# Sums of squares in the projection stage of an encoder block: one fp32 product, or two single-pass products on a rounded part and its remainder

## The chip, the cores and the metric

One Trainium2 chip, one core of it. The metric is the device time of one execution of the whole kernel, in microseconds (us); lower is better. Engines are named as the profile names them: PE (TensorE, matrix products; PEld is its weight load), DVE (VectorE), ACT (ScalarE), POOL (GpSimd) and SP (SyncE, which issues most of the transfers).

## What is computed

An encoder layer over 2048 + 256 tokens of width 1024: an RMSNorm, one input projection, two token mixers beside each other (a gated convolution and a bidirectional gated delta rule with 4 heads), an output projection, a mixture of 32 experts, and a last norm. The part that the change touches is what follows the projection:

```python
def l2norm(x):
    return x * lax.rsqrt(jnp.sum(x * x, axis=-1, keepdims=True) + EPS)

proj = h @ w_in
y = b_gate * depthwise_conv_centred(c_gate * h, conv_w)
y = rmsnorm(y.reshape(bn, t, 8, 64), norm_g.reshape(8, 64))
qkv = jax.nn.silu(depthwise_conv_centred(qkv, conv_w))
q, k, v = jnp.split(qkv, [DN_QK, 2 * DN_QK], axis=-1)
q = l2norm(q.reshape(bn, t, 4, 128)) * 128 ** -0.5
k = l2norm(k.reshape(bn, t, 4, 128))
```

So the gated convolution's output is normed over groups of 64 channels, q and k over the 128 channels of a head.

## The kernel before, in words

The stages run one after the other: normalise, project, decays, delta, output, route, experts, combine. Only `project` computes something in another way after the change.

In `project` channels lie on the 128 partitions and tokens along the columns. A loop of four iterations goes through four groups of 128 channels (one head of q, k, v and z, and a quarter of the gated convolution's b, c and h). In each group there are seven jobs, `c h b q z k v`, and each job goes through six chunks of tokens: five of 409 or 410 columns and a last one of 256, the short sequence. A job on a chunk is `product`: 24 single-pass products (8 slices of the contraction, times high x high, high x low and low x high, where high and low are the rounded part and the remainder of an fp32 value) into one of six PSUM banks.

Every engine has its instructions in an order written out by hand, and waits on semaphores.

- PE, per group: for each chunk `c`, `h`, the sum of (b, chunk - 1), `b`; then for each chunk `q`, the sum of (q, chunk - 1) (for chunk 0 that of b's last chunk), `z`; then for each chunk `k`, the sum of (k, chunk - 1) (for chunk 0 that of q's last), `v`; then the sum of k's last chunk, and back to the loop's start.
- A sum (`sums`, L468) is one fp32 product of a constant matrix with the squares, into one of two banks: `ones` (128 x 128) adds up all channels for q and k, `group` (two blocks of 64) adds up the channels of a norm group for b. It waits for `squared`.
- ACT: moves products out of PSUM (`to_raw` L503, `to_side` L515 and L520), takes silus (`silu`, L526), the square that a sum waits for (`square`, L534) and the root of the sum (`roots`, L542).
- DVE: the gates of b (L589, L611), the three steps of each convolution (`conv`: L599, L601, L603) and the norm (`norm`: reciprocal L618, multiply L621 or L623). In the k loop a chunk is convolution of k, norm of (k, chunk - 1), convolution of v.
- POOL splits each next weight tile into its rounded part (L427) and remainder (L429). SP loads those tiles (L357) and stores the results (L374 and L366) in one order, so that a load can stand behind a store that waits.

`masks` (POOL, in the normalise stage) builds the constant matrices.

Of the kernel before, what the change touches and what calls it, by code (L numbers as in the profile page):

```python
# [29 lines left out]
P = 128  # L30
# [103 lines left out]
def masks(pool, k, set0, sel):  # L134

    fills = [(k["ones"], 1.0), (k["tri"], 1.0), (k["neg"], 0.0), (k["lower"], 1.0), (k["group"], 1.0), (k["lvl"], 0.0)]
# [5 lines left out]
    halves = k["group"][:, :].rearrange("p (b r) -> p b r", b=2)  # L142
# [3 lines left out]
    pool.affine_select(out=halves, in_=halves, compare_op=ALU.is_ge, fill=0.0, base=63,  # L146
                       pattern=[[64, 2], [0, 64]], channel_multiplier=-1)
# [9 lines left out]
    pool.wait_ge(sel, len(levels) + 1)  # L157
# [126 lines left out]
def project(nc, k, dram, hT, feat, ab_rows):  # L284
# [9 lines left out]
    with ExitStack() as ctx:  # L294
# [6 lines left out]
        sq, nrm = b.sb("squares", [P, CW]), b.sb("norms", [P, CW])  # L301
# [8 lines left out]
        w_high, chain, convolved, silued, squared, inverted, normed, begun, cleared, ab_set = (b.sem(n) for n in  # L310
            "w_high conv_taps convolved silued squared inverted normed splits_begun zero_cleared ab_set".split())
# [11 lines left out]
        def item(j, c):  # L323
            return {"b": c, "q": NC + c, "k": 2 * NC + 2 * c, "v": 2 * NC + 2 * c + 1}[j]

# [120 lines left out]
        def _(pe):  # L446
# [45 lines left out]
        def _(act):  # L492
# [35 lines left out]
            def square(j, c, g):  # L528
                cols, o = geometry(c)[3], out[item(j, c) % 4]
# [4 lines left out]
                act.activation(sq[:, 0:cols], o[:, 0:cols], ACT.Square).then_inc(squared, 1)  # L534
# [37 lines left out]
        def _(dve):  # L572
            dve.memset(zero[:, :], 0.0).then_inc(cleared, 1)
# [38 lines left out]

            def norm(j, c, g):
# [12 lines left out]
            with dve.Fori(0, G) as g:  # L626
                for c in range(NC):
                    gate_h(c, g)
# [4 lines left out]
                for c in range(NC):  # L633
                    conv("q", c, g)
                    norm(*(("q", c - 1) if c else ("b", NC - 1)), g)
                for c in range(NC):
                    conv("k", c, g)
                    norm(*(("k", c - 1) if c else ("q", NC - 1)), g)
                    conv("v", c, g)
                norm("k", NC - 1, g)  # L640


def decays(nc, k, ab_rows, gates, O):
# [3 lines left out]
    with ExitStack() as ctx:  # L647
# [22 lines left out]
        def _(pe):  # L670
# [5 lines left out]
            for d in range(2):  # L676
                pe.matmul(pg[d][:, 0], k["tri"][:, d, :], gg[:, d], start=True, stop=True, skip_group_check=True)
                m = pe.matmul(pg[d][:, 1], k["ones"][:, :], gg[:, d], start=False, stop=True, skip_group_check=True)
# [47 lines left out]
def delta(nc, k, gates, feat, O):  # L726
# [12 lines left out]
    with ExitStack() as ctx:  # L739
# [123 lines left out]
        def _(pe):  # L863
# [10 lines left out]
            def products(a, r, n):  # L874

                for d, v, e in lanes:
                    q, kk, vv = (lambda h, o=o: v["in"][:, o * HEADS + h, :] for o in range(3))
                    if n == 0:
# [3 lines left out]
                        pe.matmul(v["A"][0][:, :, :], k["ones"][:, :], v["dg"][:, :, :], start=True, stop=True).then_inc(e["gsum"], 1)  # L882
# [437 lines left out]
def route(nc, k, lg, gate, slot, table, idx):  # L1320
# [3 lines left out]
    with ExitStack() as ctx:  # L1324
# [57 lines left out]
        def _(pe):  # L1382
            pe.wait_ge(both_set, 1)
            for h in range(2):
                pe.matmul(rank[h][:, :, :], k["lower"][:, :], both[:, h * H:(h + 1) * H, :], start=True, stop=True)
                m = pe.matmul(tot[h][:, :, :], k["ones"][:, :], both[:, h * H:(h + 1) * H, :], start=True, stop=True)
# [514 lines left out]
def encoder(nc, dram, y):  # L1901
    with ExitStack() as ctx:
# [11 lines left out]
        k["ones"], k["lower"], lg = u.sb("ones", [P, P]), u.sb("lower", [P, P]), u.sb("lg", [P, NT, NG + NE])  # L1914
        with ExitStack() as mixers:
            m = Bufs(nc, mixers)
            k.update({
                "group": m.sb("group", [P, P]), "tri": m.sb("tri", [P, 2, P]), "neg": m.sb("neg", [P, 2, P]),
# [5 lines left out]
            with ExitStack() as c2:  # L1924
# [6 lines left out]
                with nc.cleanup_on_exit():  # L1931
                    project(nc, k, dram, hT, feat, ab_rows)
# [57 lines left out]
```

## Time and profile before

| what | value |
| --- | --- |
| median of 3 runs | 3273.41 us (3271.73 to 3274.8) |
| the profiled execution, its span | 3280.3 us |
| PE busy | 2858.0 us (87%) |
| DVE busy | 2044.5 us (62%) |
| ACT busy | 974.9 us (30%) |
| POOL busy | 1239.3 us (38%) |
| the fp32 sums, by the fp32 product's records | 144 (two for each of 72 sums) |

The span is from the first to the last instruction of one profiled execution; no time of that execution beside its span is given. The profile's chain of waits that ended last lies in the last stage, `combine`, so the projection is read by its stretch of time: tables of busy time by window, and the timeline of each engine in it. A row of a timeline gives start, duration, engine, line, operation, what is written and read, shapes, and in brackets how long the engine was idle just before and what ended that.

### The profile page before, as it was taken

Reading aid. Unit: us, or ns where it says so; the run is one execution under the profiler, and the core shown is the slowest. Engines: PE = TensorE matmul, PEld = TensorE weight load, DVE = VectorE, ACT = ScalarE, POOL = GpSimd, SP = SyncE. Lnnn points to the kernel's source line nnn. Section 1 sums busy time; section 2 is a strip of 40 time slices with the busy share of each in tenths; the row PEclk is TensorE's granted clock in tenths of the full one; section 3 lists DMA queues with packets and bytes.
Section 4 is the critical chain, followed back from the end, with each engine's and each line's share of the span. In section 5 each row is a group of like instructions: output and inputs, shape, how many; then the busy total and the mean of one; then the engine's idle time right before and its main releaser. Section 6 shows DMA issues by size and latency. Waiting matters only on the chain. (4 is left out here: it accounts for less than half of the span.)

```text
span 3280.3 us, 48264 instructions
## 1 busy us (share of the span) xinstructions
PE 2858.0 (87%) x16338; PEld 2528.5 (77%) x16339; DVE 2044.5 (62%) x2266; ACT 974.9 (30%) x1814; POOL 1239.3 (38%) x929
## 2 busy tenths in 40 slices
PE   5999999999879999999997997497899999999940
PEld 4998989989758888888886886376777788778730
DVE  5464564645446766666673333879768567877836
ACT  5152341524422222222222221122223222223223
POOL 3010111001056666556662221443445445434434
PEclk6999999999989999999998998699999999999975
DMA  4011111111111110111104442489476566767649
GB/s 148 32 56 36 52 61 37 55 35 54 33 42 39 38 32 26 38 38 38 39 20 137 153 138 93 155 300 348 174 261 260 214 249 238 270 221 273 246 151 342
DMA packets 223030, 424.40 MB, mean 129 GB/s; under 512 B 14465, under 2 KB 103649, under 8 KB 222818
## 3 DMA queue, kind: packets, MB, share of 16 engines
q1 hardware_dynamic: 201984, 340.35, 29.7%
q0 software_dynamic: 13328, 55.06, 4.6%
q10 hardware_dynamic: 7634, 27.79, 2.1%
q8 instruction: 63, 1.03, 0.1%
q14 instruction: 21, 0.17, 0.0%
HBM read 343.31 MB, written 87.18 MB: 131 GB/s over the span
## 5 line engine op out<-in xcount | busy, mean ns | idle before, releaser
L450 PE MATMUL project_proj<-hT_high,project_w_high 128*128 128x412 f32 (+3 forms) x1392 | 496.5, 357 | 28.5 <-issue 10.9
L450 PE MATMUL project_proj<-hT_low,project_w_high 128*128 128x412 f32 (+3 forms) x1392 | 474.8, 341 | 0.0
L450 PE MATMUL project_proj<-hT_high,project_w_low 128*128 128x412 f32 (+3 forms) x1392 | 474.8, 341 | 0.0
L817 POOL TENSOR_TENSOR delta_M<-delta_lt,lvl 128x512 f32<-128x512 f32 x252 | 331.9, 1358 | 58.5 <-DVE delta_lt L1031 58.5
L1584 DVE TENSOR_TENSOR experts_w_low<-experts_w_whole,experts_w_high 128x2048 fp32r<-128x2048 f32 x128 | 349.3, 2729 | 4.4
L1678 PE MATMUL experts_h<-experts_w_high,experts_xT_high 128*128 x848 | 338.0, 399 | 12.0 <-POOL experts_xT_low L1628 7.8
L1678 PE MATMUL experts_h<-experts_w_low,experts_xT_high 128*128 x848 | 337.6, 398 | 0.0
L1678 PE MATMUL experts_h<-experts_w_high,experts_xT_low 128*128 x848 | 336.0, 396 | 0.0
L450 PEld LDWEIGHTS project_proj<-hT_high,project_w_high 128*128 128x128 f32 (+1 forms) x1392 | 261.3, 188 | 45.6 <-issue 31.9
L1582 DVE CAST experts_w_high<-experts_w_whole 128x2048 fp32r<-128x2048 f32 x128 | 190.8, 1491 | 169.2 <-DMA experts_w_whole<-in_w_dram 169.1
L866 PE MATMUL delta_prep<-delta_Tm,delta_M 128*128 128x128 f32 x1728 | 245.0, 288 | 49.8 <-DVE delta_qkT L1045 40.0
L427 POOL CAST project_w_high<-project_w_whole 128x1024 fp32r<-128x1024 f32 x28 | 30.5, 1088 | 644.0 <-DMA project_w_whole<-in_w_tiles_dram 644.0
L450 PEld LDWEIGHTS project_proj<-hT_low,project_w_high 128*128 128x128 f32 (+1 forms) x1392 | 261.4, 188 | 14.4 <-issue 9.8
L1052 DVE TENSOR_TENSOR delta_R<-delta_R,delta_prep 128x512 f32<-128x512 f32 x216 | 145.8, 675 | 199.8 <-PE delta_prep L866 199.8
L866 PEld LDWEIGHTS delta_prep<-delta_Tm,delta_M 128*128 128x128 f32 x1728 | 214.8, 196 | 70.1 <-DVE delta_Tm L1038 62.1
L450 PEld LDWEIGHTS project_proj<-hT_high,project_w_low 128*128 128x128 f32 (+1 forms) x1392 | 260.9, 187 | 5.2 <-issue 0.7
L858 ACT ACTIVATE delta_X<-delta_prep 128x512 f32<-128x512 f32 x216 | 129.0, 597 | 444.3 <-PE delta_prep L866 444.3
L1699 PE MATMUL experts_ye<-experts_w_high,experts_gT_high 128*128 128x512 f32 x424 | 179.1, 422 | 65.7 <-DVE experts_w_low L1598 53.5
L1618 POOL COPY experts_ix<-idx 128x1 int32 (+1 forms) x55 | 31.8, 577 | 540.4 <-PE experts_xg_turned L1671 534.3
L866 PE MATMUL delta_prep<-delta_R,delta_X 128*128 128x128 f32 x1728 | 223.7, 284 | 0.0
L866 PEld LDWEIGHTS delta_prep<-delta_R,delta_X 128*128 128x128 f32 x1728 | 215.3, 198 | 0.0
L1678 PEld LDWEIGHTS experts_h<-experts_w_high,experts_xT_high 128*128 128x128 f32 x848 | 160.3, 189 | 51.2 <-issue 14.1
(270 smaller groups left out, 5727.5 us busy)
## 6 DMA issues: line engine op xcount, KB each, us to landing
experts_w_whole<-in_w_dram SPq DMA_DIRECT2D x128, 1024.0 KB, 10.5
experts_w_whole<-in_w_dram SPq DMA_DIRECT2D x32, 2048.0 KB, 18.4
delta_qkv<-feat SPq DMA_DIRECT2D x36, 768.0 KB, 4.7
y_rows<-experts_yout ACTq DMA_DIRECT2D x53, 512.0 KB
project_w_whole<-in_w_tiles_dram SPq DMA_DIRECT2D x28, 512.0 KB, 3.7
feat<-project_out SPq DMA_DIRECT2D x48, 205.0 KB, 1.9
normalise_x<-in_x_dram SPq DMA_DIRECT2D x18, 512.0 KB, 3.3
output_xres<-in_x_dram SPq DMA_DIRECT2D x18, 512.0 KB, 5.7
```

What stands on the lines that cost most here:

```text
L427: pool.tensor_copy(high[s][:, :, :], whole[s][:, :, :]).then_inc(w_high, 1)
L450: r = pe.matmul(dst, w[s][:, kt, 0:m], x[:, kt, lo:hi], start=kt == 0 and i == 0, stop=kt == KD - 1 and i == 2)
L817: pool.tensor_tensor(v["M"][:, l], v["lt"][:, :, :], bcast(k["lvl"][:, d, l, :], HEADS, 1), ALU.mult).then_inc(e["M_set"], 1)
L858: act.activation(v["X"][:, :, :], v["A"][1][:, :, :], ACT.Copy).then_inc(e["X_set"], 1)
L866: m = pe.matmul(out[:, h], lhsT(h), rhs(h), start=start and h == 0, stop=stop, skip_group_check=True)
L1052: dve.tensor_tensor(v["R"][r][:, :, :], v["R"][r][:, :, :], v["A"][0][:, :, :], ALU.subtract).then_inc(e["R_set"], 1)
L1582: dve.tensor_copy(high, loaded).then_inc(e["w_high_set"], 1)
L1584: m = dve.tensor_tensor(low, loaded, high.bitcast(F32), ALU.subtract)
L1618: pool.tensor_copy(ix[p][:, :], idx[:, bass.ds(blk, 1)]).then_inc(e["ix_set"], 1)
L1678: m = pe.matmul(out[:, :], x[p][:, kt, :], w, start=kt == 0 and i == 0, stop=kt == KD - 1 and i == 2)
L1699: m = pe.matmul(Y[n][:, :], g[:, c, :], w, start=c == 0 and i == 0, stop=c == FF // P - 1 and i == 2)
```

## The change

The square is taken twice on ACT, once as fp32 (`squares_whole`) and once rounded into fp32r (`squares_high`). DVE subtracts the rounded one from the first, in place, into `squares_low`. The sum is then two single-pass products, of `squares_high` and of `squares_low`, added up in PSUM. `ones` and `group` become fp32r; POOL fills `lower` first and copies it into both. Other users of `ones` read it as fp32. The norms take over the memory of `lg`, the router's logits, which is used later. Column counts of squares and sums are rounded up to even, and DVE clears the four output buffers once, so that the odd column is defined.

```diff
     halves = k["lower"][:, :].rearrange("p (b r) -> p b r", b=2)
...
+    pool.tensor_copy(k["group"][:, :], k["lower"][:, :]).then_inc(sel, 1)
+    pool.wait_ge(sel, 3)
+    pool.memset(k["lower"][:, :], 1.0).then_inc(set0, 1)
+    pool.wait_ge(set0, n + 1)
+    pool.tensor_copy(k["ones"][:, :], k["lower"][:, :])
...
-        sq, nrm = b.sb("squares", [P, CW]), b.sb("norms", [P, CW])
+        (sq,), (sq_low,) = over(nc, b, ("squares",), [P, CW])
+        sq_high, nrm = b.sb("squares_high", [P, CW], F32R), lg[:, :, :].rearrange("p t c -> p (t c)")
...
             def sums(j, c, g):
-                n, cols = norm_no(j, c), geometry(c)[3]
-                pe.wait_ge(squared, g * NORMS + (n + 1))
+                n, cols = norm_no(j, c), even(geometry(c)[3])
+                pe.wait_ge(sq_split, g * NORMS + (n + 1))
                 pe.wait_ge(nfree[n % 2], g * (NORMS // 2) + (n // 2 + 1))
                 weights = k["group"] if j == "b" else k["ones"]
-                pe.matmul(nbank[n % 2][:, 0:cols], weights[:, :], sq[:, 0:cols], start=True, stop=True).then_inc(nready[n % 2], 1)
+                pe.matmul(nbank[n % 2][:, 0:cols], weights[:, :], sq_high[:, 0:cols], start=True, stop=False)
+                pe.matmul(nbank[n % 2][:, 0:cols], weights[:, :], sq_low[:, 0:cols], start=False, stop=True).then_inc(nready[n % 2], 1)
...
             def square(j, c, g):
-                cols, o = geometry(c)[3], out[item(j, c) % 4]
+                cols, o = even(geometry(c)[3]), out[item(j, c) % 4]
...
-                act.activation(sq[:, 0:cols], o[:, 0:cols], ACT.Square).then_inc(squared, 1)
+                act.activation(sq[:, 0:cols], o[:, 0:cols], ACT.Square)
+                act.activation(sq_high[:, 0:cols], o[:, 0:cols], ACT.Square).then_inc(squared, 1)
...
         def _(dve):
+            for o in out:
+                dve.memset(o[:, :], 0.0)
...
+            def split_squares(j, c, g):
+                n, cols = norm_no(j, c), even(geometry(c)[3])
+                dve.wait_ge(squared, g * NORMS + (n + 1))
+                dve.tensor_tensor(sq_low[:, 0:cols], sq[:, 0:cols], sq_high[:, 0:cols].bitcast(F32), ALU.subtract).then_inc(sq_split, 1)
...
                 for c in range(NC):
+                    if c:
+                        split_squares("b", c - 1, g)
                     gate_h(c, g)
...
                 for c in range(NC):
+                    split_squares(*(("q", c - 1) if c else ("b", NC - 1)), g)
                     conv("q", c, g)
                     norm(*(("q", c - 1) if c else ("b", NC - 1)), g)
                 for c in range(NC):
+                    split_squares(*(("k", c - 1) if c else ("q", NC - 1)), g)
                     conv("k", c, g)
                     norm(*(("k", c - 1) if c else ("q", NC - 1)), g)
                     conv("v", c, g)
+                split_squares("k", NC - 1, g)
                 norm("k", NC - 1, g)
```

On DVE, at the start of the k loop (the norm of q's last chunk, the convolution of v's chunk 0 into `out1`, then that of k's chunk 1), the order before:

```order
L618 RECIPROCAL project_norms<-project_norms 128x256
L623 TENSOR_TENSOR project_out3<-project_out3,project_norms 128x256
L599 TENSOR_SCALAR project_out1<-project_raw1,cw_qkv 128x409
L601 SCALAR_TENSOR_TENSOR project_out1<-project_raw1,cw_qkv,project_out1 128x409
L603 SCALAR_TENSOR_TENSOR project_out1<-project_raw1,cw_qkv,project_out1 128x409
L599 TENSOR_SCALAR project_out2<-project_raw0,cw_qkv 128x410
L601 SCALAR_TENSOR_TENSOR project_out2<-project_raw0,cw_qkv,project_out2 128x410
```

And now:

```order
L638 RECIPROCAL lg<-lg 128x256
L643 TENSOR_TENSOR project_out3<-project_out3,lg 128x256
L614 TENSOR_SCALAR project_out1<-project_raw1,cw_qkv 128x409
L616 SCALAR_TENSOR_TENSOR project_out1<-project_raw1,cw_qkv,project_out1 128x409
L618 SCALAR_TENSOR_TENSOR project_out1<-project_raw1,cw_qkv,project_out1 128x409
L631 TENSOR_TENSOR project_squares_low<-project_squares_whole,project_squares_high 128x410
L614 TENSOR_SCALAR project_out2<-project_raw0,cw_qkv 128x410
L616 SCALAR_TENSOR_TENSOR project_out2<-project_raw0,cw_qkv,project_out2 128x410
```

The subtraction for (k, 0), L631, stands behind all three steps of v's convolution; before, nothing that a sum waits for stood there. At the group's end it is the same with (k, 5). On ACT, in the q loop, the order before is:

```order
L526 ACTIVATE project_out2<-project_out2 128x409
L534 ACTIVATE project_squares<-project_out2 128x409
L503 ACTIVATE project_raw1<-project_proj2 128x412
L542 ACT_TABLE_LOAD
L542 ACTIVATE project_norms<-project_nsum0,eps128 128x409
```

And now:

```order
L538 ACTIVATE project_out2<-project_out2 128x409
L546 ACTIVATE project_squares_whole<-project_out2 128x410
L547 ACTIVATE project_squares_high<-project_out2 128x410
L515 ACTIVATE project_raw1<-project_proj2 128x412
L555 ACT_TABLE_LOAD
L555 ACTIVATE lg<-project_nsum0,eps128 128x409
```

The second square stands right behind the first, ahead of the next chunk's move out of PSUM.

## Rows read from the trace of the kernel before

**Rows 1.** Busy time by window: length, busy of PE, PEld, DVE, ACT, POOL, clock, DMA.

```profile
72.00:908.00 836.00, 799.47 (x4320) 759.28 (x4320) 444.18 (x495) 298.46 (x486) 97.06 (x57) 0.97 0.13 45
```

**Rows 2.** Waits, 72 to 908 us: total us, times, longest.

```profile
PE project_nsum L468 <- ACT project_squares L534: 16.2, 15, 2.7
```

**Rows 3.** Timeline of PE about the sum of (q, 1), group 0.

```profile
180.30 0.36 PE L450 MATMUL project_proj<-hT_high,project_w_low 128*128 128x412 f32 x1
...
181.37 0.35 PE L450 MATMUL project_proj<-hT_low,project_w_high 128*128 128x412 f32 x1
```

**Rows 4.** Timeline of PE and ACT before the sums of (q, 4) and (b, 5).

```profile
207.72 0.28 PE L450 MATMUL project_proj<-hT_low,project_w_high 128*128 128x256 f32 x1
207.84 0.28 PE L450 MATMUL project_proj<-hT_high,project_w_low 128*128 128x256 f32 x1
208.28 0.95 PE L468 MATMUL project_nsum<-project_squares,ones 128*128 128x409 f32 x2 [0.17 <-ACT project_squares L534]
...
160.72 0.42 ACT L534 ACTIVATE project_squares<-project_out 128x256 f32<-128x256 f32 x1 [7.42 <-DVE project_out L611]
161.18 0.48 PE L468 MATMUL project_nsum<-project_squares,group 128*128 128x256 f32 x1 [1.27 <-ACT project_squares L534]
```

**Rows 5.** Timeline of ACT: the square of (k, 4) and the silu of (v, 4).

```profile
262.83 0.55 ACT L534 ACTIVATE project_squares<-project_out 128x409 f32<-128x409 f32 x1
263.28 0.53 ACT L526 ACTIVATE project_out<-project_out 128x409 f32<-128x409 f32 x1
```

**Rows 6.** Timelines of DVE, POOL and PE at the end of group 0.

```profile
269.23 0.59 DVE L623 TENSOR_TENSOR project_out<-project_out,project_norms 128x409 f32<-128x409 f32 x1
...
272.72 0.48 DVE L603 SCALAR_TENSOR_TENSOR project_out<-project_raw,cw_qkv,project_out 128x256 f32<-128x256 f32 x1
...
269.40 2.61 POOL L429 TENSOR_TENSOR project_w_low<-project_w_whole,project_w_high 128x1024 fp32r<-128x1024 f32 x1
...
269.96 1.22 PE L468 MATMUL project_nsum<-project_squares,ones 128*128 128x256 f32 x2 [2.65 <-ACT project_squares L534]
```

**Rows 7.** Timelines of ACT and PEld: squares and sums of (q, 2) and (k, 2).

```profile
188.24 0.55 ACT L534 ACTIVATE project_squares<-project_out 128x410 f32<-128x410 f32 x1
190.03 0.19 PEld L468 LDWEIGHTS project_nsum<-project_squares,ones 128*128 128x128 f32 x1
...
243.51 0.55 ACT L534 ACTIVATE project_squares<-project_out 128x410 f32<-128x410 f32 x1
245.15 0.37 PEld L468 LDWEIGHTS project_nsum<-project_squares,ones 128*128 128x128 f32 x2
```

**Rows 8.** Timelines of POOL, DVE and PEld at (k, 0): group 0, then group 2.

```profile
225.18 2.60 POOL L429 TENSOR_TENSOR project_w_low<-project_w_whole,project_w_high 128x1024 fp32r<-128x1024 f32 x1
225.69 2.54 DVE L603 SCALAR_TENSOR_TENSOR project_out<-project_raw,cw_qkv,project_out 128x409 f32<-128x409 f32 x1
225.65 0.19 PEld L468 LDWEIGHTS project_nsum<-project_squares,ones 128*128 128x128 f32 x1
...
627.06 2.54 DVE L603 SCALAR_TENSOR_TENSOR project_out<-project_raw,cw_qkv,project_out 128x409 f32<-128x409 f32 x1
626.47 0.19 PEld L468 LDWEIGHTS project_nsum<-project_squares,ones 128*128 128x128 f32 x1
```

**Rows 9.** Timelines of DVE and ACT at the end of group 3.

```profile
871.11 0.35 DVE L599 TENSOR_SCALAR project_out<-project_raw,cw_qkv 128x256 f32<-128x256 f32 x1
...
872.01 0.48 DVE L603 SCALAR_TENSOR_TENSOR project_out<-project_raw,cw_qkv,project_out 128x256 f32<-128x256 f32 x1
...
872.96 1.28 ACT L542 ACT_TABLE_LOAD   x1
```

**Rows 10.** Busy time by window, columns of rows 1.

```profile
274.62:280.10 5.48, 5.48 (x16) 5.33 (x17) 3.96 (x3) 0.81 (x2) 3.41 (x2) 0.50 0.11 32
...
159.57:161.18 1.61, 0.34 (x2) 0.00 (x1) 1.11 (x2) 0.47 (x3) 0.33 (x1) 1.00 0.00 0
```

**Rows 11.** DMA queues, 270.9 to 273.2 us: packets, MB, share of 16 engines.

```profile
q8 instruction: 1, 0.02, 5.1%
```

More of the change, by code:

```diff
@@ L134, in masks @@
 def masks(pool, k, set0, sel):
-    fills = [(k["ones"], 1.0), (k["tri"], 1.0), (k["neg"], 0.0), (k["lower"], 1.0), (k["group"], 1.0), (k["lvl"], 0.0)]
+    fills = [(k["tri"], 1.0), (k["neg"], 0.0), (k["lower"], 1.0), (k["lvl"], 0.0)]
     for buf, v in fills:
@@ L140, in masks @@
     pool.wait_ge(set0, n)
-    halves = k["group"][:, :].rearrange("p (b r) -> p b r", b=2)
+    halves = k["lower"][:, :].rearrange("p (b r) -> p b r", b=2)
     pool.affine_select(out=halves, in_=halves, compare_op=ALU.is_ge, fill=0.0, base=0,
@@ L146, in masks @@
     pool.affine_select(out=halves, in_=halves, compare_op=ALU.is_ge, fill=0.0, base=63,
-                       pattern=[[64, 2], [0, 64]], channel_multiplier=-1)
+                       pattern=[[64, 2], [0, 64]], channel_multiplier=-1).then_inc(sel, 1)
+    pool.wait_ge(sel, 2)
+    pool.tensor_copy(k["group"][:, :], k["lower"][:, :]).then_inc(sel, 1)
[3 more added lines that the diff above has]
+    pool.tensor_copy(k["ones"][:, :], k["lower"][:, :])
+    n += 1
     levels = [(1 << l, d, k["lvl"][:, d, l, :].rearrange("p (b h r) -> p b h r", h=2, r=1 << l)[:, :, 1 - d, :])
@@ L156, in masks @@
                            pattern=[[-2 * s, P // (2 * s)], [0, s]], channel_multiplier=1).then_inc(sel, 1)
-    pool.wait_ge(sel, len(levels) + 1)
+    pool.wait_ge(sel, len(levels) + 3)
     for s, d, v in levels:
@@ L281, in _, with project @@
             masks(pool, k, filled, selected)
-def project(nc, k, dram, hT, feat, ab_rows):
+def project(nc, k, dram, hT, feat, ab_rows, lg):
     with ExitStack() as ctx:
@@ L309, in project @@
         stored, side_stored = sems("stored", 4), sems("side_stored", 2)
-        w_high, chain, convolved, silued, squared, inverted, normed, begun, cleared, ab_set = (b.sem(n) for n in
-            "w_high conv_taps convolved silued squared inverted normed splits_begun zero_cleared ab_set".split())
+        w_high, chain, convolved, silued, squared, sq_split, inverted, normed, begun, cleared, ab_set = (b.sem(n) for n in
+            "w_high conv_taps convolved silued squared squares_split inverted normed splits_begun zero_cleared ab_set".split())
         block = ctx.enter_context(nc.Block())
@@ L324, in item, with even @@
             return {"b": c, "q": NC + c, "k": 2 * NC + 2 * c, "v": 2 * NC + 2 * c + 1}[j]
+        def even(n):
+            return n + n % 2
         def norm_no(j, c):
@@ L677, in _ @@
                 pe.matmul(pg[d][:, 0], k["tri"][:, d, :], gg[:, d], start=True, stop=True, skip_group_check=True)
-                m = pe.matmul(pg[d][:, 1], k["ones"][:, :], gg[:, d], start=False, stop=True, skip_group_check=True)
+                m = pe.matmul(pg[d][:, 1], k["ones"][:, :].bitcast(F32), gg[:, d], start=False, stop=True, skip_group_check=True)
             m.then_inc(sums, 1)
@@ L881, in products @@
                         pe.wait_ge(e["gsum_in"], a + 1)
-                        pe.matmul(v["A"][0][:, :, :], k["ones"][:, :], v["dg"][:, :, :], start=True, stop=True).then_inc(e["gsum"], 1)
+                        pe.matmul(v["A"][0][:, :, :], k["ones"][:, :].bitcast(F32), v["dg"][:, :, :], start=True, stop=True).then_inc(e["gsum"], 1)
                     elif n == 1:
@@ L1385, in _ @@
                 pe.matmul(rank[h][:, :, :], k["lower"][:, :], both[:, h * H:(h + 1) * H, :], start=True, stop=True)
-                m = pe.matmul(tot[h][:, :, :], k["ones"][:, :], both[:, h * H:(h + 1) * H, :], start=True, stop=True)
+                m = pe.matmul(tot[h][:, :, :], k["ones"][:, :].bitcast(F32), both[:, h * H:(h + 1) * H, :], start=True, stop=True)
             m.then_inc(pe_s, 1)
@@ L1913, in encoder @@
         u = Bufs(nc, until_routed)
-        k["ones"], k["lower"], lg = u.sb("ones", [P, P]), u.sb("lower", [P, P]), u.sb("lg", [P, NT, NG + NE])
+        k["ones"], k["lower"], lg = u.sb("ones", [P, P], F32R), u.sb("lower", [P, P]), u.sb("lg", [P, NT, NG + NE])
         with ExitStack() as mixers:
@@ L1917, in encoder @@
             k.update({
-                "group": m.sb("group", [P, P]), "tri": m.sb("tri", [P, 2, P]), "neg": m.sb("neg", [P, 2, P]),
+                "group": m.sb("group", [P, P], F32R), "tri": m.sb("tri", [P, 2, P]), "neg": m.sb("neg", [P, 2, P]),
                 "lvl": m.sb("lvl", [P, 2, LEVELS, P]),
@@ L1931, in encoder @@
                 with nc.cleanup_on_exit():
-                    project(nc, k, dram, hT, feat, ab_rows)
+                    project(nc, k, dram, hT, feat, ab_rows, lg)
             gates = m.sb("gates", [P, 2, NT, 5 * HEADS])
```

## The prediction, before the changed kernel ran

> **What bounds the kernel now.** The table by stage comes first [rows 1]: from 72 to 908 us, the projection, TensorE (PE) is busy for 799.5 of 836 us at 0.97 of its full clock. So a microsecond that PE saves or loses there is one of the whole kernel; VectorE (DVE, 444 us) and ScalarE (ACT, 298 us) matter only where PE waits for them. The waits of the stage [rows 2] say where: PE waited 15 times, 16.2 us in all, for ACT's squares before a sum, thus at 15 of 72 sums. I write (k,4) for the sum of job k, chunk 4; chunks 0 to 4 have 409 or 410 columns, chunk 5 has 256. In the timeline the 15 are (q,4), (k,4) and (k,5) of all four groups and (b,5) of groups 0, 2 and 3. Times below are of group 0 unless said otherwise.
>
> **What the cheaper product saves.** At 412 columns PE starts a single-pass product every 0.19 us. Without a sum the second product after that of 180.30 would start two steps later, at 180.68; with the fp32 sum between it starts at 181.37 [rows 3], so the sum costs 0.69 us. Two single-pass products of this width are two steps, 0.38: 0.31 us saved. At 256 columns a step is 0.12 (207.72 to 207.84) [rows 4]; 0.69 in proportion is 0.43, less two steps 0.19 saved. In all 60 x 0.31 + 12 x 0.19 = **20.9 us**, if nothing comes late.
>
> **What it adds before each sum.** A second square on ACT: a square and the next independent instruction start 0.45 apart (262.83, 263.28) [rows 5], so the second ends 0.45 after the first. Then a subtraction on DVE: a tensor-tensor of 409 columns takes 0.59 [rows 6]. The trace has no DVE step that waits for a square; PE starts 0.04 after one that it waited for (160.72 + 0.42 to 161.18) [rows 4], and I take that for DVE too. PE's own wake-up is in the old chain already. The chain grows by 0.45 + 0.04 + 0.59 = **1.08 us**, and at 256 columns by some 0.8, in the proportion of the squares' 0.42 to 0.55.
>
> Cover: the square of (q,2) ended at 188.79 and the sum's weight load began at 190.03, 1.24 us later; at (k,2) 244.06 and 245.15, 1.09 [rows 7]; the b sums have a whole job more between. Against a need of 1.08 and the wake-up, 1.12, that is enough for b and q and about even for k. I cost (b,0) to (b,4), (q,0) to (q,3) and the like at nothing; if the chain is longer by 0.2, some 28 sums lose 0.2 each, 5.6 us.
>
> **Where PE waits already, all of it is lost.** (q,4) and (k,4) stand behind a short job: its last product starts at 207.84, and the sum not 0.12 later but at 208.28 [rows 4]. 4 groups x 2 x 1.08 = 8.6 us lost. (b,5) waits 1.27 us [rows 4], because DVE's gate comes late; it loses 0.8, and the 0.31 won at (b,4) just ahead goes into the same wait: 3 x 1.11. Group 1, which doesn't wait there today, I count half. Together 3.9.
>
> **Where the subtraction queues on DVE.** DVE executes in order, and in the k loop the subtraction for (k,c) stands behind the whole convolution of (v,c). For c = 0 in groups 0 to 2 that convolution runs beside GpSimd's splitting of the next weights: its last step takes 2.54 us, from 225.69 to 228.23, while GpSimd's subtraction runs from 225.18 to 227.78 [rows 8]. Nothing on PE waited for it: the sum's weight load began at 225.65. Now it can begin at 228.23 + 0.04 + 0.59 + 0.04 = 228.90, a hole of **3.25 us**. Group 1 repeats these figures; group 2 gives 629.60 + 0.67 - 626.47 = 3.80 [rows 8]. With the 0.19 of (q,5), won just ahead and swallowed three times, 10.9 us. Group 3 splits no next weights and has none of this. (k,1) is covered again, since DVE catches up in the hole.
>
> (k,5) comes last in a group, behind (v,5). Today the multiply of the norm starts at 269.23, just ahead of GpSimd's subtraction of 269.40 to 272.01; the convolution behind it ends at 273.20, and the sum, which doesn't ask for it, goes at 269.96 [rows 6]. Now (k,4) is 1.08 late and 0.31 shorter, so the multiply would start at 270.0; GpSimd's subtraction, whose load is issued behind the silu of (v,4) that the second square delays by 0.45, runs until about 272.4, and I expect the multiply to be held to its end like the step of rows 8, to 272.5. A free convolution of 256 columns takes 1.38 (871.11 to 872.49) [rows 9], subtraction and wake-ups 0.5: the sum goes at 274.4, 4.4 late, of which 0.77 is (k,4)'s own. Left are 3.6 x 3 = 10.9 us. The pause at the loop's end, up to 274.62 [rows 10], doesn't hide it: the packet of instructions fetched in that pause falls between 270.9 and 273.2, behind the sum [rows 11]. In group 3 ACT reaches the last square root at 872.96, held by the silu of (v,5) [rows 9]; the sum's result now comes about 0.75 after that, and its 0.19 saves nothing: 0.9.
>
> **What costs nothing.** GpSimd's two or three more small mask instructions lie in the normalise stage, where it afterwards waits for the first weights. DVE's four clears of the output buffers run while PE still waits for those weights. The norms in the router's buffer and the odd column rounded up change no size that a row could tell.
>
> **The clock.** Behind the hole at a group's end the granted clock is 0.50 of full, 1.2 GHz, and 16 products fill 5.48 us, 0.34 each instead of 0.19; in the 1.6 us hole before (b,5) it stayed at 1.00 [rows 10]. The new holes of 3.3 us lie between. Each may cost nothing, or up to 5.48 x (1 - 0.19/0.34) = 2.4 us; I take 1.0, 3.0 in all, since the hole is nearer in length to the short one.
>
> **Sum.** Saved 20.9; lost 8.6 + 3.9 + 10.9 + 10.9 + 0.9 = 35.2, and 3.0 by the clock: **17.3 us slower**. The profiled execution spans 3280.3 us, so about 3297.6 there; the median of the runs is 3273.41, 0.2% less, and 3273.4 + 17.3 = **3290.7 us** is my figure. Without the clock's loss and with half of (k,5)'s term it is +9, with the full clock loss and thin covers +27: 3282 to 3300.
>
> **Rivals.** *Faster.* The holes before (k,0), (k,5) and (b,5) exist only where DVE meets GpSimd's splitting. SP issues the loads in turn with stores; if they land elsewhere, the 10.9 of (k,0) and the 3.9 of (b,5) go with today's three waits of 1.27, and (k,5) loses about 1 in a group. Lost are then 8.6 + 3 + 0.9 = 12.5, won 20.9 + 3.8: 12 us faster, 3261. It decides by whether (v,0) ends before 224.9, 3.3 us earlier. For it speaks that the loads' times hang on semaphores that the change moves; against it, that three groups show the same 2.54 us.
>
> *About no change.* Half of the collisions vanish, or the clock stays and DVE sends its remainder earlier: +3 to +7, about 3279.
>
> *The subtraction itself is caught.* A DVE step beside GpSimd's subtraction lasts until that ends, 2.54 us [rows 8]. If the new step meets it once more in each of three groups, 3 x (2.54 - 0.59) = 6 us: 3297; with thin covers too, 3302. The Trainium skill, "SBUF — State Buffer", Who interferes with whom, states that a DVE instruction with two SBUF inputs contends with a GpSimd instruction that reads SBUF; the new subtraction is of that kind, and rows 8 agree for another step of that kind.
>
> *It doesn't do what it says.* If a single-pass product with these weights costs half an fp32 sum, nothing is saved: 17.3 + 20.9 gives 3312.
>
> **Chances.** Forecast 0.70, faster rival 0.06, no change 0.13, subtraction caught 0.08, no saving 0.03. A difference of 0.2%, 6.5 us, is what a measurement of this kernel can tell from none. Faster 0.06, same 0.14, slower 0.80. The range leaves out the faster rival, the no-saving case and a little at each end: 3277 to 3302.
>
> **What would show it.** A free sum should put the second product after it 0.76 behind the one before it, not 1.07. PE's waits before sums should grow from 16.2 to about 50 us, ended by DVE's subtraction; three holes of over 3 us should stand before (k,0) in groups 0 to 2, none in group 3, and the hole before (k,5) should pass 6 us in groups 0 to 2. A time below 3280 without those holes would mean that the collisions moved; waits above 0.2 at (q,0) to (q,3), that I took the chain too short.

## The result and the profile after

| kernel | median of its runs | ratio to before (95% interval) |
| --- | --- | --- |
| before | 3273.27 us (3271.73 to 3274.8) | |
| the change | 3298.16 us (3288.84 to 3303.82) | 1.0073 (1.0054 to 1.0093) |
| the change, run again | 3291.99 us (3290.38 to 3300.66) | 1.0068 (1.0054 to 1.0082) |

The change makes the kernel 0.7% slower: 24.9 us by the first medians, 18.7 by the second (before was then 3273.32). The forecast was 3290.7, with a range of 3277 to 3302; the first median lies 7.5 above the forecast, the second 1.3.

The profiled execution says less at first sight: its span is 3287.2, only 6.9 us above the 3280.3 of before. So the time has to be taken by stage. A stage's length here is from its first to its last instruction in the trace:

| us | projection | all after it |
| --- | --- | --- |
| before | 842.5 | 2372.0 |
| before, run again | 839.3 | 2359.1 |
| the change | 858.1 | 2363.5 |
| the change, run again | 857.0 | 2366.5 |

The projection is 15.6 us longer (17.7 in the second pair). The stages after it compute the same thing in both kernels, and differ by 13 us between two executions of the same kernel; that moves a single span by nearly as much as the change does. Only the profiled executions have a trace, and those of the change (3288.84 and 3290.38) were the fastest of its runs, so how the medians' difference divides among the stages is not shown.

The page of the changed kernel, part 1 (busy time, share, instructions): PE has less work by 21 us in the whole span, DVE and ACT have 41 and 30 us more.

```profile
PE 2836.9 (86%) x16338; PEld 2524.6 (77%) x16339; DVE 2085.7 (63%) x2342; ACT 1005.1 (31%) x1886; POOL 1240.2 (38%) x930
```

Where PE's gain went stands in the waits of the changed kernel from 72 to 925 us (total, times, longest). The row of before [rows 2] had 16.2 us and named ACT's square; now DVE's subtraction ends them, and further ones count at the weight load.

```profile
PE project_nsum L479 <- DVE project_squares_low L631: 50.3, 19, 6.9
PEld project_nsum L479 <- DVE project_squares_low L631: 33.4, 8, 7.1
PEld project_nsum L479 <- issue: 21.7, 11, 3.4
```

These rows overlap, since a load and its product wait for the same thing. Counted once for each sum, as the hole before its weight load, that is the time by which the load starts later than one step behind the load ahead of it (the trace's own idle times are within 0.1 of these), PE stood still 20.5 us in before and **56.4** in the change (17.2 and 54.9 in the second pair):

| hole before the sum, us, groups 0 to 3 | before | the change |
| --- | --- | --- |
| (b,5) | 1.61, 0, 1.73, 1.59 | 2.83, 1.48, 1.48, 2.93 |
| (q,4) | 0.44 each | 1.49 each |
| (k,0) | 0 | 3.40, 3.38, 3.24, 0.01 |
| (k,4) | 0.53 each | 1.57 each |
| (k,5) | 2.93 each | 6.46, 6.96, 7.13, 4.46 |

Now the places themselves, in timelines of the changed kernel. A free sum, PE about (q,1), answers to [rows 3]: the second product after the sum starts 0.75 behind the one before the sum (178.92 to 179.67) where it was 1.07, so this free sum is cheaper by 0.32 us (0.30 to 0.32 at the other sums of this width, 0.19 at 256 columns, by the same reading).

```profile
178.92 0.36 PE L461 MATMUL project_proj<-hT_high,project_w_low 128*128 128x412 f32 x1
179.12 0.34 PE L479 MATMUL project_nsum<-project_squares_high,ones 128*128 128x410 f32 x1
...
179.67 0.35 PE L461 MATMUL project_proj<-hT_low,project_w_high 128*128 128x412 f32 x1
```

The longer chain, ACT and DVE at (k,4). The second square starts 0.45 behind the first, and the subtraction 0.03 behind its end and takes 0.59:

```profile
264.58 0.55 ACT L546 ACTIVATE project_squares_whole<-project_out 128x410 f32<-128x410 f32 x1
265.03 0.53 ACT L547 ACTIVATE project_squares_high<-project_out 128x410 fp32r<-128x410 f32 x1
...
265.59 0.59 DVE L631 TENSOR_TENSOR project_squares_low<-project_squares_whole,project_squares_high 128x410 fp32r<-128x410 f32 x1 [0.75 <-ACT project_squares_high L547]
```

(k,0) of group 0 answers to [rows 8]. Its squares are done at 223.11 (222.58 + 0.53). The subtraction stands behind the convolution of (v,0), whose last step lasts as long as GpSimd's, so it starts at 226.54, and PE's load comes 3.40 us late. The trace writes "issue" there; what came last is the subtraction, ended at 227.11.

```profile
222.58 0.53 ACT L547 ACTIVATE project_squares_high<-project_out 128x410 fp32r<-128x410 f32 x1
223.62 2.56 POOL L440 TENSOR_TENSOR project_w_low<-project_w_whole,project_w_high 128x1024 fp32r<-128x1024 f32 x1
224.12 2.50 DVE L618 SCALAR_TENSOR_TENSOR project_out<-project_raw,cw_qkv,project_out 128x409 f32<-128x409 f32 x1
226.54 0.57 DVE L631 TENSOR_TENSOR project_squares_low<-project_squares_whole,project_squares_high 128x410 fp32r<-128x410 f32 x1
227.24 0.19 PEld L479 LDWEIGHTS project_nsum<-project_squares_high,ones 128*128 128x128 f32 x1 [3.40 <-issue]
```

The end of group 0 answers to [rows 6]. The multiply of the norm, which took 0.59 before, is caught by GpSimd's subtraction and lasts 2.58; the convolution of (v,5) and the subtraction follow, and the sum goes at 275.99, where before it went at 269.96.

```profile
271.51 2.34 POOL L440 TENSOR_TENSOR project_w_low<-project_w_whole,project_w_high 128x1024 fp32r<-128x1024 f32 x1
271.72 2.58 DVE L643 TENSOR_TENSOR project_out<-project_out,lg 128x409 f32<-128x409 f32 x1
...
275.51 0.42 DVE L631 TENSOR_TENSOR project_squares_low<-project_squares_whole,project_squares_high 128x256 fp32r<-128x256 f32 x1
...
275.99 0.58 PE L479 MATMUL project_nsum<-project_squares_high,ones 128*128 128x256 f32 x1 [6.19 <-DVE project_squares_low L631]
```

### The profile page after: what moved, and what is told of

The parts are those of the page before. It is cut to its first block and busy times, and to the rows that moved or that the text cites. A ratio compares the mean times of both kernels' runs of the same rounds, so it can differ in the third digit from the quotient of the medians.

```text
span 3287.2 us, 48413 instructions
## 1 busy us (share of the span) xinstructions
PE 2836.9 (86%) x16338; PEld 2524.6 (77%) x16339; DVE 2085.7 (63%) x2342; ACT 1005.1 (31%) x1886; POOL 1240.2 (38%) x930
## 5 line engine op out<-in xcount | busy, mean ns | idle before, releaser
L461 PE MATMUL project_proj<-hT_high,project_w_high 128*128 128x412 f32 (+3 forms) x1392 | 476.9, 343 | 28.1 <-issue 10.5
L1703 PE MATMUL experts_h<-experts_w_high,experts_xT_high 128*128 x848 | 338.0, 399 | 11.8 <-POOL experts_xT_low L1653 7.6
L891 PE MATMUL delta_prep<-delta_Tm,delta_M 128*128 128x128 f32 x1728 | 243.7, 287 | 49.5 <-DVE delta_qkT L1070 39.9
L638 DVE RECIPROCAL lg<-lg 128x409 f32<-128x409 f32 (+1 forms) x72 | 183.8, 2552 | 25.1 <-ACT lg L555 22.8
```

The source lines that it names most:

```text
L461: r = pe.matmul(dst, w[s][:, kt, 0:m], x[:, kt, lo:hi], start=kt == 0 and i == 0, stop=kt == KD - 1 and i == 2)
L638: dve.reciprocal(r, r).then_inc(inverted, 1)
L891: m = pe.matmul(out[:, h], lhsT(h), rhs(h), start=start and h == 0, stop=stop, skip_group_check=True)
L1703: m = pe.matmul(out[:, :], x[p][:, kt, :], w, start=kt == 0 and i == 0, stop=kt == KD - 1 and i == 2)
```

## The experiments

The theory is the prediction's: two effects that add, some 21 us won by cheaper sums and some 35 lost in holes that DVE's and ACT's order makes. The experiments measure each alone and then move the order.

**Both kernels again**, unedited, to see how far the projection differs from execution to execution.

> The kernel before, unchanged, once more. Theory (holes before sums, nothing else): the projection lasts 842 to 843 us as in the first profile, and any spread of the whole time lies in later stages, above all in the last one, which took 111.6 us in that profile. Rival (the whole kernel drifts by chip and run): the projection differs by over 3 us as well.

Measured: 3275.85 us, ratio 1.0005 (0.9994 to 1.0016); projection 839.3, 3.2 us shorter than the first time. The expectation missed: this is outside 842 to 843 and just past the 3 us of the rival. A hole before (b,5) stands in one group of four there instead of three, 3.3 us less in all, and all other holes are the same. So those at (b,5) come and go within one kernel, which the theory hadn't said.

> The changed kernel, unchanged, once more: its four runs lay between 3288.8 and 3303.8 us. Theory: the projection is 14 to 18 us longer than before in every profile (the holes are the same, only the number of them behind which the granted clock falls, none to three, differs by 1.5 us each), and the rest of the spread is in the later stages, which compute the same. Rival (the holes themselves vary from run to run, with the collisions on DVE): the projection differs by 5 us or more between this profile and the first, and the holes before (k,0) are not 3.2 to 3.4 us again.

Measured: the 3291.99 of the first table, projection 857.0, which is 14.5 and 17.7 above the two executions of before, as expected. The holes repeat, but those before (k,0) are not 3.2 to 3.4 again, as the rival had it: 3.16, 3.71 and 3.93.

**The products alone.** The sums take the rounded squares as soon as ACT has them; the first square and the subtraction are left out, and `squares_low` is cleared once.

```diff
-                pe.wait_ge(sq_split, g * NORMS + (n + 1))
+                pe.wait_ge(squared, g * NORMS + (n + 1))
...
-                act.activation(sq[:, 0:cols], o[:, 0:cols], ACT.Square)
...
+            dve.memset(sq_low[:, :].bitcast(F32), 0.0)
...
-                    split_squares(*(("k", c - 1) if c else ("q", NC - 1)), g)
```

> The two single-pass products without the longer chain: one square, rounded, no subtraction, the second product adds zeros (so the remainder is left out of the sums). Theory: the 20.9 us of cheaper products come, less some 1 us swallowed by the wait at (b,5): the projection is 19 to 20 us shorter than before, about 823, and the whole about 3253. Rival (products with these weights are not cheaper, or what is won at a sum is lost at the next wait): within 5 us of before.

Measured: 3253.18 us (3252.89 to 3259.8), ratio 0.9949 (0.9934 to 0.9964); projection 818.3, 24.2 and 21.0 below the two executions of before, more than the 19 to 20 expected. No hole stands at (b,5) in this execution, where before had 4.9 and 1.6 us there; leaving those out, the products gave 19.3 and 19.4. The other waits for squares stay as they were, 0.43 at (q,4) and 2.93 at (k,5). Waits, 72 to 885 us:

```profile
PE project_nsum L479 <- ACT project_squares_high L546: 12.2, 12, 2.7
```

**The chain alone.** ACT and DVE do all that the change has them do, and PE waits for it, but each sum is one fp32 product, of the rounded part only.

```diff
-                pe.matmul(nbank[n % 2][:, 0:cols], weights[:, :], sq_high[:, 0:cols], start=True, stop=False)
-                pe.matmul(nbank[n % 2][:, 0:cols], weights[:, :], sq_low[:, 0:cols], start=False, stop=True).then_inc(nready[n % 2], 1)
+                pe.matmul(nbank[n % 2][:, 0:cols], weights[:, :].bitcast(F32), sq_high[:, 0:cols].bitcast(F32), start=True, stop=True).then_inc(nready[n % 2], 1)
```

> The longer chain without the cheaper products: two squares and the subtraction as in the change, the sum waits for the subtraction but is one fp32 product of the rounded squares (so the remainder is left out of the sums). Theory: 35 us of holes and no saving: the projection lasts 875 to 880 us, 18 to 20 more than with the change, the whole about 3310 to 3318. Rival (a longer sum gives the chain more cover, so the holes shrink with it): 868 us or less, under 10 more than with the change.

Measured: 3314.5 us (3310.79 to 3319.08), ratio 1.0128 (1.0112 to 1.0144); projection 879.2, as expected, 36.7 and 39.9 above before. Holes 54.8 us, like the change's, so the longer sum gave no cover that shows; waits, 72 to 945 us:

```profile
PE project_nsum L479 <- DVE project_squares_low L630: 48.7, 19, 6.5
```

What follows: the two halves add up to the whole. Against the mean of the two executions of before, 840.9, they are -22.6 and +38.3, together +15.7; the change is +17.2 and +16.1. The difference is within the 3 us by which before differs from itself.

**DVE's order.** Only the place of the subtraction changes: for (k,0) and (k,5) it stands ahead of the convolution of v.

```diff
-                    split_squares(*(("k", c - 1) if c else ("q", NC - 1)), g)
+                    if c != 1:
+                        split_squares(*(("k", c - 1) if c else ("q", NC - 1)), g)
...
+                    if c in (0, NC - 1):
+                        split_squares("k", c, g)
                     conv("v", c, g)
-                split_squares("k", NC - 1, g)
```

> The changed kernel, with DVE's subtractions for (k,0) and (k,5) put ahead of the convolution of v instead of behind it. Theory (what is late is DVE, caught by GpSimd's splitting; the place of the subtraction only decides which sum pays): the 3.2 to 3.9 us hole before (k,0) shrinks to under 0.7, but v's convolution is now held and (k,1) gets a hole of 1.5 to 2.2 in groups 0 to 2; before (k,5) the multiply ahead of it is still held, so its hole shrinks by 1 to 1.5 only; the projection is 6 to 11 us shorter than with the change, 847 to 852. Rival (the place alone made the holes): both holes shrink by over 2.5 us with none at (k,1), and the projection is 18 us shorter or more, 840 or less.

Measured: 3288.4 us (3282.48 to 3294.83), ratio 1.0049 (1.0032 to 1.0065), before being 3272.55; projection 857.8, no shorter than the change's. The expectation missed. The timeline of group 0 shows the sum of (k,0) free (0.15 late) and the hole of 3.08 one sum later, at (k,1): the convolution of v is still held by GpSimd, so DVE comes late to the norm and to the next subtraction.

```profile
220.87 0.73 DVE L631 TENSOR_TENSOR project_squares_low<-project_squares_whole,project_squares_high 128x410 fp32r<-128x410 f32 x1 [2.95 <-ACT project_squares_high L547]
221.23 2.63 POOL L440 TENSOR_TENSOR project_w_low<-project_w_whole,project_w_high 128x1024 fp32r<-128x1024 f32 x1
221.52 2.57 DVE L614 TENSOR_SCALAR project_out<-project_raw,cw_qkv 128x409 f32<-128x409 f32 x1
...
221.72 0.19 PEld L479 LDWEIGHTS project_nsum<-project_squares_high,ones 128*128 128x128 f32 x1 [0.15 <-issue]
...
231.32 0.53 ACT L547 ACTIVATE project_squares_high<-project_out 128x410 fp32r<-128x410 f32 x1
231.36 0.59 DVE L643 TENSOR_TENSOR project_out<-project_out,lg 128x409 f32<-128x409 f32 x1
...
233.56 0.58 DVE L631 TENSOR_TENSOR project_squares_low<-project_squares_whole,project_squares_high 128x410 fp32r<-128x410 f32 x1
...
234.20 0.29 PEld L479 LDWEIGHTS project_nsum<-project_squares_high,ones 128*128 128x128 f32 x1 [3.08 <-DVE project_squares_low L631]
```

Not all of the 3.08 is DVE's lateness: the squares of (k,1) are done at 231.85 and the norm's multiply at 231.95, but this order leaves (k,1)'s subtraction behind the convolution of (v,1), some 1.6 us more.

In group 0 (k,5) did shrink, from 6.46 to 5.31. In all 50.5 us of holes are left; and the clock, at 0.50 behind (k,0) in one of three groups of the change, was at 0.50 behind (k,1) in all three here, and once at (b,5). Holes 5.9 us fewer, three more falls of the clock, about 1.5 us each (below): the projection stays. Taking one instruction out from behind a blocked one moved the hole to the next.

**The order alone, in the kernel before.** The silu and square that a sum waits for go ahead of the moves that nobody waits for, and the last gate of b ahead of the norm; no product changes.

```diff
                     roots(*(("q", c - 1) if c else ("b", NC - 1)), g)
-                    to_side("z", c, g)
                     silu("q", c, g)
                     square("q", c, g)
+                    to_side("z", c, g)
...
+                    if c == NC - 1:
+                        silu("k", c, g)
+                        n = norm_no("k", c - 1)
+                        act.wait_ge(nready[n % 2], g * (NORMS // 2) + (n // 2 + 1))
+                        square("k", c, g)
                     roots(*(("k", c - 1) if c else ("q", NC - 1)), g)
+                    if c < NC - 1:
+                        silu("k", c, g)
+                        square("k", c, g)
                     to_raw("v", c, g)
-                    silu("k", c, g)
-                    square("k", c, g)
...
+                    if c == NC - 1:
+                        gate_b(c, g)
                     if c:
                         norm("b", c - 1, g)
-                    gate_b(c, g)
+                    if c < NC - 1:
+                        gate_b(c, g)
```

> The kernel before with its fp32 sums, and another order: on ACT the silu and square of q come before the move of z, and those of k before the move of v (for the last chunk before the root as well); on DVE the last gate of b comes before the norm. Theory (each wait before a sum is a chain that starts too late on ACT or DVE): the holes before (q,4), (k,4) and (b,5) vanish and the one before (k,5) falls from 2.9 to under 1, so the projection is 11 to 16 us shorter than before, 824 to 830, the whole about 3260. Rival (ACT or DVE falls behind in the new order and the waits only move): within 5 us of before.

Measured: 3260.2 us (3254.89 to 3264.08), ratio 0.9959 (0.9944 to 0.9974); projection 827.3, as expected. No sum is late any more. Not all of the 20.5 us of holes is won: PE waits 14.4 us for the split of the last weights at the stage's end, where before waited 9.0, and 1.8 for weights once more. The weight loads of (q,4) and (q,5) in group 0 carry no bracket, where (q,4) was late in before [rows 4]:

```profile
205.33 0.31 PEld L468 LDWEIGHTS project_nsum<-project_squares,ones 128*128 128x128 f32 x2
213.30 0.38 PEld L468 LDWEIGHTS project_nsum<-project_squares,ones 128*128 128x128 f32 x2
```

**The change with that order**, and each q and k subtraction as soon as its squares can be there; the shortened diff shows DVE's part, the rest is as above.

```diff
                 for c in range(NC):
-                    split_squares(*(("q", c - 1) if c else ("b", NC - 1)), g)
+                    if c == 0:
+                        split_squares("b", NC - 1, g)
                     conv("q", c, g)
                     norm(*(("q", c - 1) if c else ("b", NC - 1)), g)
+                    split_squares("q", c, g)
                 for c in range(NC):
-                    split_squares(*(("k", c - 1) if c else ("q", NC - 1)), g)
                     conv("k", c, g)
+                    if c == NC - 1:
+                        split_squares("k", c, g)
                     norm(*(("k", c - 1) if c else ("q", NC - 1)), g)
+                    if c < NC - 1:
+                        split_squares("k", c, g)
                     conv("v", c, g)
-                split_squares("k", NC - 1, g)
```

> The changed kernel, with that order of ACT and DVE and the subtractions right behind the squares. Theory: the longer chain then has cover at every sum, the saving of the products comes whole and the old holes go too: the projection lasts 800 to 812 us, 46 to 58 less than with the change, the whole about 3234 to 3246, below both kernels. Rival (the extra 0.6 us of DVE for each sum makes DVE late in the k loop, where GpSimd's splitting holds it): holes of over 1 us at (k,0) or (k,1) remain and the projection lasts 820 us or more.

Measured: 3255.15 us (3252.56 to 3259.68), ratio 0.9947 (0.9932 to 0.9963); projection 822.8, so the expectation missed, and the time is the rival's. The wait of 14.1 us at the stage's end was not in the theory. Holes of 17.2 us are left: 1.4 to 2.3 before (b,5), 0.8 to 1.3 before (k,1) in groups 0 to 2, 1.6 before (k,5). Against the order alone, which has none, the cheaper products thus give 20.9 - 17.2 = 3.7; measured are 4.5.

At (k,0) no hole is left, though GpSimd now holds the subtraction itself, for 2.61 in group 0. Its squares are done at 217.34, 3.7 before the sum's load; with DVE's order alone moved they were done at 220.83, 0.9 before it.

```profile
216.81 0.53 ACT L547 ACTIVATE project_squares_high<-project_out 128x410 fp32r<-128x410 f32 x1
217.08 2.46 POOL L440 TENSOR_TENSOR project_w_low<-project_w_whole,project_w_high 128x1024 fp32r<-128x1024 f32 x1
217.37 2.61 DVE L637 TENSOR_TENSOR project_squares_low<-project_squares_whole,project_squares_high 128x410 fp32r<-128x410 f32 x1
...
221.01 0.19 PEld L479 LDWEIGHTS project_nsum<-project_squares_high,ones 128*128 128x128 f32 x1
```

In group 0 the subtraction of (b,5) stands behind the norm of (b,4), whose reciprocal alone takes 2.70 of DVE:

```profile
155.21 2.70 DVE L644 RECIPROCAL lg<-lg 128x409 f32<-128x409 f32 x1
157.95 0.65 DVE L647 SCALAR_TENSOR_TENSOR project_out<-project_out,cg_mix,lg 128x409 f32<-128x409 f32 x1
158.51 0.42 DVE L637 TENSOR_TENSOR project_squares_low<-project_squares_whole,project_squares_high 128x256 fp32r<-128x256 f32 x1
...
158.98 0.19 PEld L479 LDWEIGHTS project_nsum<-project_squares_high,group 128*128 128x128 f32 x1 [2.33 <-DVE project_squares_low L637]
```

**Placed.** Two more moves: that subtraction ahead of the norm, and SP's load of the weights for the stage's very last products, which stood behind the last stores, as soon as q is done in the last group. The second has nothing to do with the change.

```diff
+                if not more:
+                    computed(sp, "q", NC - 1, g)
+                    sp.dma_start(whole[3][:, :, 0:16], dram["w_ab"]).then_inc(w_loaded[3], 16)
...
-            sp.dma_start(whole[3][:, :, 0:16], dram["w_ab"]).then_inc(w_loaded[3], 16)
...
                         gate_b(c, g)
+                        split_squares("b", c, g)
...
-                    if c == 0:
-                        split_squares("b", NC - 1, g)
```

> The reordered kernel with two more moves: DVE's subtraction for (b,5) ahead of the norm of (b,4) instead of behind it, and the load of the small ab weights issued by SP when the last group's q is done instead of after the last store. Theory: the holes of 1.4 to 2.3 us before (b,5) vanish (4 groups, 7.7 us) and PE no longer stands 14 us behind the last sum, where it waits for GpSimd's split of the ab weights (some 9 to 14 us): the projection lasts 800 to 808 us, 15 to 23 less than the reordered one, the whole about 3232 to 3241. Rival (the b chain is bound by ACT or by GpSimd's splitting, and another wait holds PE at the end): 815 us or more.

Measured: **3233.66 us** (3230.11 to 3236.98), ratio 0.9868 (0.9849 to 0.9887) to a before of 3275.3: faster than both kernels. Projection 796.9, a little below the 800 to 808 expected, holes 10.5; one of 1.2 is left before (b,5), in group 2. Of the 25.9 us that it is shorter than the last one, 14.2 are SP's load (the second product after the stage's last sum starts 2.04 behind the one before it, and not 16.26), 6.7 are holes. For the 5 left there is an estimate of some 4: in the last run the clock was at 0.50 for 5.3 us behind the wait at the end (859.7 to 865.0, 17 products, at about half the pace: some 2.5) and for 3.4 behind (b,5) of group 2 (some 1.5), and here neither was seen.

No run has the fp32 sums with SP's load moved. Taking the same 14.2 us from the 827.3 of the order alone gives 813 as an estimate, so of what the last kernel gains some 16 us would be the cheaper sums' and the rest the order's and the load's. Waits, 72 to 925 us:

```profile
PE project_nsum L481 <- DVE project_squares_low L639: 7.9, 8, 1.4
```

## Why the prediction was right

- *The saving*: 0.30 to 0.32 and 0.19 us for a free sum, where 0.31 and 0.19 were costed; the products alone gave 21.0 to 24.2 in all against 20.9, and 19.3 to 19.4 without the holes at (b,5) that were missing in that execution.
- *The chain of 1.08*: the holes before (q,4) grew by 1.05, those before (k,4) by 1.04, so 8.4 us where 8.6 was costed.
- *Covered at no cost*: before (q,0) to (q,3) there is no hole, and before (k,2) 0.09. The cover of 1.09 at (k,2) was even, as said.
- *(k,0)*: holes of 3.40, 3.38, 3.24 and none in group 3, against 3.25, 3.25, 3.80 and none.
- *(k,5)*: the multiply was caught, as argued from one row of another step. It ended 1.8 later than I put it, 274.30, because I had reckoned it without the delay that (k,0) and a fall of the clock had already brought into the loop. The holes grew by 3.5, 4.0, 4.2, and 1.5 in group 3: 13.3 us, costed 11.8.
- *(b,5)*: the holes grew by 3.8 in the first pair and by 5.7 in the second; costed 3.9. The size is right, but the mechanism is less fixed than I wrote. In before and after alike the hole varies with the DVE step that GpSimd's splitting meets, as the last rows of this section show.
- *The clock*: I took 1.0 for each of three holes. It was nothing behind some and 1.5 behind others (below), 1.5 in all in the profiled execution and 3.0 in the second, so the 3.0 was a middle value that came out once. The reason given for it, the length of the hole, did not decide.

Together the holes grew by 35.9 where 35.2 was costed; 35.9 + 1.5 - 20.9 = 16.5, and the projection grew by 15.6. PE's four pauses behind the groups' last sums, which the prediction took as unchanged, were 1.8 us shorter in all (19.6 for 21.4; they were 0.4 shorter in the second pair). The forecast of +17.3 lies between the 15.6 and the 17.7 of the second pair. That it comes this near is in part luck, since the terms missed in both directions: in the first pair (k,0) by 0.9 and the clock by 1.5 were costed too high, (k,5) by 1.5 too low. That the rest of the medians' +24.9 and +18.7 is the spread of the later stages is argued, not shown.

Of the rivals, *faster* needed the collisions to move: they stayed, in all three groups. *About no change* needed half of them to vanish, or +3 to +7, and +15.6 is outside that. *No saving* is refuted by the free sum and by the products alone. *The subtraction itself is caught* was half right: not for 2.54 in each of three groups, but at (b,5) in groups 1 and 2 the step took 1.40 instead of 0.42, and that is part of (b,5)'s growth. Here it is in group 1, after the rows of group 0, in which an earlier step is caught:

```profile
152.22 2.45 POOL L440 TENSOR_TENSOR project_w_low<-project_w_whole,project_w_high 128x1024 fp32r<-128x1024 f32 x1
...
152.46 2.50 DVE L618 SCALAR_TENSOR_TENSOR project_out<-project_raw,cw_mix,project_out 128x256 f32<-128x256 f32 x1
...
160.35 0.19 PEld L479 LDWEIGHTS project_nsum<-project_squares_high,group 128*128 128x128 f32 x1 [2.83 <-DVE project_squares_low L631]
...
364.11 2.60 POOL L440 TENSOR_TENSOR project_w_low<-project_w_whole,project_w_high 128x1024 fp32r<-128x1024 f32 x1
...
365.59 1.40 DVE L631 TENSOR_TENSOR project_squares_low<-project_squares_whole,project_squares_high 128x256 fp32r<-128x256 f32 x1 [0.79 <-ACT project_squares_high L547]
...
367.04 0.19 PEld L479 LDWEIGHTS project_nsum<-project_squares_high,group 128*128 128x128 f32 x1 [1.48 <-DVE project_squares_low L631]
```

The subtraction ends at 366.99, just behind GpSimd's 366.71. The Trainium skill, "SBUF — State Buffer", Who interferes with whom, says that a DVE instruction with two SBUF inputs contends with a GpSimd instruction that reads SBUF; this step is of that kind, and the trace agrees.

In before it is the same: in group 0, with a hole of 1.61, the last step of that convolution lasts 2.51; in group 1, with no hole, it lasts 1.14 and GpSimd's subtraction starts only at 355.87.

```profile
153.79 2.47 POOL L429 TENSOR_TENSOR project_w_low<-project_w_whole,project_w_high 128x1024 fp32r<-128x1024 f32 x1
154.02 2.51 DVE L603 SCALAR_TENSOR_TENSOR project_out<-project_raw,cw_mix,project_out 128x256 f32<-128x256 f32 x1
...
354.92 1.14 DVE L603 SCALAR_TENSOR_TENSOR project_out<-project_raw,cw_mix,project_out 128x256 f32<-128x256 f32 x1
355.87 2.45 POOL L429 TENSOR_TENSOR project_w_low<-project_w_whole,project_w_high 128x1024 fp32r<-128x1024 f32 x1
```

## What to carry to other kernels

A cheaper instruction on the bound engine is worth its saving only if its inputs come no later: cost every place where it waits by its cover, and put each added step where it really stands in its engine's order, behind whatever may be held there. Moving one step out from behind a held one passed the hole on, from (k,0) to (k,1). Starting the chain earlier on ACT took the hole before (k,0) away, although the step was still held; at (k,1) the subtraction was moved as well, and the two moves were not tried apart. When the profiled spans disagree with the medians, compare by the stage that was changed.

## What the hardware showed

The granted clock behind holes of nearly equal length differed. In the changed kernel's windows (columns of [rows 1]) it is 0.51 in the 3.4 us behind the hole of 3.40 before (k,0) in group 0, and 1.00 behind that of 3.38 in group 1:

```profile
227.94:231.30 3.36, 3.36 (x11) 3.24 (x10) 2.81 (x4) 1.89 (x2) 0.00 (x0) 0.51 0.18 62
...
434.60:438.00 3.40, 3.40 (x20) 3.39 (x19) 2.85 (x4) 1.89 (x2) 0.00 (x0) 1.00 0.18 62
```

11 products lie there instead of 20, at 1.2 GHz instead of 2.4. One such fall cost about 1.5 us: from the sum of (k,0) to that of (k,1) the shift against before grew by 1.13 in group 0, and shrank by 0.43 in group 1, where the clock did not fall. In the second execution of the same kernel it fell behind group 1's hole, of 3.71:

```profile
431.30:434.70 3.40, 3.40 (x12) 3.29 (x11) 2.85 (x4) 1.89 (x2) 0.00 (x0) 0.50 0.18 62
```

Holes of 3.1 to 3.9 us were thus followed by a slow stretch in one, two or three groups of three, depending on kernel and execution. Length alone does not tell it: behind the holes of 2.83 and 2.93 before (b,5) in the change the clock stayed, behind one of 2.83 with DVE's order moved and one of 2.21 in the reordered kernel it fell. At the end of group 0 of the change the clock was low for longer, 13.7 us from 272.2 to 285.9, but most of that PE stood still, in the hole and in the pause at the loop's end. What ran at the low clock behind the pause in this group was no more than before (15 products in 4.90 us, 16 in 5.48 [rows 10]):

```profile
281.00:285.90 4.90, 4.90 (x15) 4.76 (x16) 1.51 (x2) 0.00 (x0) 1.22 (x1) 0.50 0.11 33
```

The hole before (b,5) varied between groups and executions of one kernel, 0 or 1.6 to 1.7 in before, 1.5 to 2.9 in the change, with the time at which GpSimd's splitting fell on DVE's steps. What moves that time was not tried.
